# Two transformer blocks on one core: VectorE copies the head sums, and six places in the order of the queues change

**Profiler page.** How to read it: one execution, slowest core, us unless ns; L and a number is a source line. 1 busy time by engine, 2 the same in 40 slices (tenths; PEclk the granted TensorE clock), 3 DMA queues, 4 the chain that set the end, 5 groups by cost and what they waited for, 6 DMA issues and landing times.

```text
span 1073.5 us, 16740 instructions
## 1 busy us (share of the span) xinstructions
PE 1057.4 (99%) x6364; PEld 902.9 (84%) x6364; DVE 762.3 (71%) x1329; ACT 618.3 (58%) x1039; POOL 77.6 (7%) x96
## 2 busy tenths in 40 slices
PE   9999999999999999999999999999999999999997
PEld 7988888888888998888888888798988777989886
DVE  5889777677666889776776666777766667777564
ACT  6777744434436767654354345665757557657572
POOL 1110110000000110110000000003002000030120
PEclk9999999999999999999999999999999999999999
DMA  9854255555656634355546655544453455443531
GB/s 330 254 151 124 98 188 180 195 178 167 210 195 203 189 109 129 109 166 197 195 157 203 206 179 176 175 145 136 135 172 123 140 175 181 153 137 123 174 132 65
DMA packets 89183, 178.62 MB, mean 166 GB/s; under 512 B 8976, under 2 KB 20624, under 8 KB 89104
## 3 DMA queue, kind: packets, MB, share of 16 engines
q1 hardware_dynamic: 88384, 176.15, 50.6%
q10 hardware_dynamic: 720, 1.40, 0.4%
HBM read 176.48 MB, written 1.05 MB: 165 GB/s over the span
## 4 chain that ended last, share of the span: by engine, by line
PE 86%; DVE 7%; ACT 3%; issue 2%; DMA 0%; POOL 0%; DVEq 0%; POOLq 0%; ACTq 0%
PE bank L853 20%; PE bank L855 19%; PE bank L854 19%; PE bank L919 11%; PE bank L921 5%; DVE w_lo L1829 2%; PE bank L1007 2%; PE bank L956 2%; PE bank L1064 1%; PE bank L1041 1%; DVE vecs L1838 1%; PE bank L1083 1%; PE bank L1082 1%; PE bank L1030 1%; PE bank L1338 1%
## 5 line engine op out<-in xcount | busy, mean ns | idle before, releaser
L1829 DVE TENSOR_TENSOR w_lo<-raw,w_hi 128x1024 fp32r<-128x1024 f32 (+1 forms) x319 | 388.6, 1232 | 172.8 <-ACT w_hi L1409 170.8
L1409 ACT ACTIVATE w_hi<-raw 128x1024 fp32r<-128x1024 f32 (+1 forms) x319 | 330.7, 1052 | 176.6 <-PE bank L855 98.4
L919 PE MATMUL bank<-h_parts,w_hi 128*128 128x512 f32 x512 | 181.0, 397 | 0.3
L853 PE MATMUL bank<-h_parts,w_hi 128*128 128x256 f32 x512 | 149.2, 291 | 0.0
L854 PE MATMUL bank<-h_parts,w_hi 128*128 128x256 f32 x512 | 144.7, 283 | 0.0
L855 PE MATMUL bank<-h_parts,w_lo 128*128 128x256 f32 x512 | 144.7, 283 | 0.0
L921 PE MATMUL bank<-h_parts,w_lo 128*128 128x256 f32 x512 | 143.6, 280 | 0.0
L853 PE MATMUL bank<-w_hi,h_parts 128*128 128x512 f32 (+1 forms) x352 | 140.7, 400 | 2.4 <-DVE w_lo L1829 1.2
L855 PE MATMUL bank<-w_hi,h_parts 128*128 128x512 f32 (+1 forms) x352 | 136.0, 386 | 0.0
L854 PE MATMUL bank<-w_lo,h_parts 128*128 128x512 f32 (+1 forms) x352 | 135.9, 386 | 0.0
L919 PEld LDWEIGHTS bank<-h_parts,w_hi 128*128 128x128 f32 x512 | 96.1, 188 | 24.0 <-issue 1.3
(11 more groups left out here) (298 smaller groups left out, 1530.0 us busy)
## 6 DMA issues: line engine op xcount, KB each, us to landing
raw<-in_w_in SPq DMA_DIRECT2D x143, 512.0 KB, 3.9
raw<-in_w_ff SPq DMA_DIRECT2D x128, 512.0 KB, 4.3
raw<-in_w_out SPq DMA_DIRECT2D x40, 512.0 KB, 3.3
raw<-in_w_in SPq DMA_DIRECT2D x8, 404.0 KB, 4.7
xn<-in_cmp_w SPq DMA_DIRECT2D x8, 256.0 KB, 4.9
x_sb<-in_x SPq DMA_DIRECT2D x2, 512.0 KB, 8.9
mix<-in_cmp_w SPq DMA_DIRECT2D x4, 256.0 KB, 5.9
gain<-in_cmp_w SPq DMA_DIRECT2D x4, 256.0 KB, 5.4
```

Source lines behind the costliest of these rows:

```text
L853: pe.matmul(out_ap, s_hi, m_hi, start=start, stop=False, **kw)
L919: pe.matmul(ps[:, :].rearrange("p (a t) -> p a t", a=2), hi[:, kk, f], h_parts[:, :, k, :], start=k == 0, stop=False, skip_group_check=True)
L1409: act.activation(slot(w_hi, u), slot(raw, u), ACT.Copy).then_inc(hi_ready, 1)
L1829: dve.tensor_tensor(slot(w_lo, u), slot(raw, u), slot(w_hi, u).bitcast(F32), ALU.subtract)\
```

**Old kernel.**

| what | us |
|---|---|
| median of 3 runs | 1075.29 |
| lowest, highest | 1074.47, 1077.71 |
| the profiled execution | 1075.58 |
| its span, first to last instruction | 1073.5 |
| TensorE matmuls under way in the span | 1057.4 |

**Computes.**

```
for l in range(2):                       # first block
    h = rmsnorm(x, norm_mix[l]);  proj = h @ w_in[l]          # 1024 x 3476
    y_m = mlstm(...)   # 4 heads of 128: h = num / max(|den|, exp(-m)), then rmsnorm of h, times sigmoid(o)
    y_b = moba(...);  y_n = nsa(...)                          # 12 softmax heads in all ("att1")
    x = x + concat(y_m, y_b, y_n) @ w_out[l]
    x = x + relu(rmsnorm(x) @ w_ff1[l])**2 @ w_ff2[l]         # 1024 x 4096 x 1024
for l in range(2):                       # second block
    p = rmsnorm(x, g_pre) @ w_in_2[l]                         # 1024 x 6152
    lam = exp(sum(lv[0]*lv[1])) - exp(sum(lv[2]*lv[3])) + lambda_init
    ya = diff_attention(lam); yb = stick_breaking(...); yc = forgetting_attention(...)   # "diff", "stick", "fox"
    x = x + rms_norm(concat(ya, yb, yc) * silu(gates) @ w_out_2[l], g_post)
```

**Change tried.** The `h_num` copy of each head goes from ScalarE to VectorE, where it waits for both squares; ScalarE then waits for its own squares, too. In a tail, `at_unit` of the fourth accumulator becomes `first + 1` (it was `first + 3`), and that of the third norm turn `first + 2` (it was `first + 3`). The turn `mix_turn` 0 and, on VectorE alone, unit 6 of the out projection take one weight part less ahead. ff1's first two tiles use the banks 0, 1, 2, 5 and 3, 4, 6, 7. E (and N) come before T (and C) within a step. The dot products are made at the start of `forget_log`. The first two transfers of ScalarE are swapped.

```diff
--- before.py
+++ after.py
@@ -170,7 +170,7 @@
 
         for c, a in enumerate(order):
             step("tail", *name, a)
-            at_unit[(*name, "acc", a)] = first + 1 if c < 3 else len(units)
+            at_unit[(*name, "acc", a)] = first + 1
             if n is not None:
                 step("to_norm", *name, a, n)
                 if 1 <= c < 3:
@@ -178,6 +178,7 @@
                     at_unit[steps[-1]] = first + 1
         if n is not None:
             norm_turn(n, order[2] // 2, order[2] % 2)
+            at_unit[steps[-1]] = first + 2
 
     def columns_of(kind, h):
 
@@ -358,6 +359,7 @@
                 step("mlstm_end", l, 1, 1)
             if p == 30:
                 single(4, "mix_turn", 0, l, 0)
+                at_unit["mix_turn", 0, l, 0] -= 1
             if p == 31:
                 single(5, "mix_turn", 0, l, 1)
                 if l == 0:
@@ -366,7 +368,7 @@
 
         def ff1(t):
             for c in range(4):
-                use(("ff1", l, t, c), ((0, 1, 2, 4), (5, 6, 7, 3))[t][c] if t < 2 else 4 + c)
+                use(("ff1", l, t, c), ((0, 1, 2, 5), (3, 4, 6, 7))[t][c] if t < 2 else 4 + c)
             for q in range(4):
                 if t == 0 and q == 1:
                     norm_turn(2 * l + 1, 1, 1)
@@ -408,7 +410,7 @@
                 at_unit[steps[-1]] = first
             step("proj_tile", 1, l, 1)
 
-        LAGS = {"diff": (("V", 4), ("T", 3), ("C", 2), ("E", 1), ("S", 0)), "fox": (("V", 3), ("T", 2), ("E", 1), ("N", 1), ("S", 0))}
+        LAGS = {"diff": (("V", 4), ("E", 1), ("T", 3), ("C", 2), ("S", 0)), "fox": (("V", 3), ("E", 1), ("N", 1), ("T", 2), ("S", 0))}
 
         def side2(p):
             if p in (33, 48):
@@ -677,6 +679,7 @@
         exp_ready = sem("exp_ready")
         inverse_ready = {kind: sem(f"inverse_ready_{kind}") for kind in BY_FEATURE}
         weights_scaled = {kind: sem(f"weights_scaled_{kind}") for kind in BY_FEATURE}
+        h_squared = sem("h_squared")
         h_ms_ready, m_ms_ready, m_rstd_ready = sem("h_ms_ready"), sem("m_ms_ready"), sem("m_rstd_ready")
         diff_weights, diff_mixed = sem("diff_weights"), sem("diff_mixed")
         nsa_mixed, mlstm_mixed = sem("nsa_mixed"), sem("mlstm_mixed")
@@ -1465,8 +1468,8 @@
                         act.wait_ge(half_arrived, 16)
                         act.activation(slot(w_hi, u)[:, 0, :], slot(raw, u)[:, 0, :], ACT.Copy).then_inc(half_hi_ready, 1)
 
+            act.dma_start(gain_cols[:, :], norm_cols[:, :]).then_inc(gain_loaded, 16)
             act.dma_start(xT[:, 0:2, :], x_turned[0]).then_inc(xT_loaded[0], 16)
-            act.dma_start(gain_cols[:, :], norm_cols[:, :]).then_inc(gain_loaded, 16)
             act.dma_start(const[:, C_ID:C_ID + P], consts[:, C_ID:C_ID + P]).then_inc(ident_loaded, 16)
             act.preload_act_table_set(LOG_EXP)
 
@@ -1586,14 +1589,14 @@
 
                         h = s[3]
                         ps = src(s)
-                        link(act.activation(h_num[:, :, h, :], ps[:, 0:258].rearrange("p (i d) -> p i d", i=NT), ACT.Copy))
                         for i in range(NT):
                             ins = act.activation(sq_out[:, :], ps[:, 129 * i:129 * i + P], ACT.Square,
                                                  accum_out=h_ss[:, i, h:h + 1])
                             if i == 0:
                                 link(ins)
                             else:
-                                free(ins, s)
+                                ins.then_inc(h_squared, 1)
+                                act.wait_ge(h_squared, MH * l + h + 1)
                     elif kind == "att1":
                         if s[2:] == ("E", 10):
                             split_to(unit_no["proj", 0, l, PROJ1[6], 1] + SLOTS)
@@ -1978,7 +1981,7 @@
                 for s in timeline[0][l]:
                     kind = s[0]
                     if s in unit_no:
-                        split_to(unit_no[s] + AHEAD)
+                        split_to(unit_no[s] + (AHEAD - 1 if s == ("out", 0, l, "unit", 6) else AHEAD))
                     elif kind == "proj_tile":
                         split_to(unit_no["proj", 1, l, 0, 2] + s[3])
                     if kind == "first_parts":
@@ -2158,6 +2161,12 @@
                         dve.wait_ge(intra_masked, MH * l + h + 1)
                         free(dve.scalar_tensor_tensor(m_probs[:, h, :], ps[:, 0:384], M_SCALE, intra[:, h, :],
                                                       ALU.mult, ALU.mult), s)
+                    elif kind == "mlstm":
+
+                        h = s[3]
+                        ps = src(s)
+                        dve.wait_ge(h_squared, MH * l + h + 1)
+                        free(dve.tensor_copy(h_num[:, :, h, :], ps[:, 0:258].rearrange("p (i d) -> p i d", i=NT)), s)
                     elif kind == "att1":
                         if s[2] == "S":
                             if l == 0 and s[3] == 0:
@@ -2272,6 +2281,10 @@
                     elif kind == "forget_log":
 
 
+                        prod = o_tmp[:, 0:2 * HD].rearrange("p (a d) -> p a d", a=2)
+                        lv = lam_v[:, l, :, :].rearrange("p (a b) d -> p a b d", b=2)
+                        tt(prod, lv[:, :, 0, :], lv[:, :, 1, :], ALU.mult)
+                        dve.tensor_reduce(lam[:, 0:2], prod, AX.X, ALU.add).then_inc(lam_dots, 1)
                         f, e = rows[0:8, 2, :], rows[0:8, 1, :]
                         dve.scalar_tensor_tensor(e, f, -1.0, f, ALU.mult, ALU.min).then_inc(gate_abs, 1)
                         dve.wait_ge(gate_log, L + l + 1)
@@ -2287,10 +2300,6 @@
                                 link(ins)
                             else:
                                 ins.then_inc(a_ready, 1)
-                        prod = o_tmp[:, 0:2 * HD].rearrange("p (a d) -> p a d", a=2)
-                        lv = lam_v[:, l, :, :].rearrange("p (a b) d -> p a b d", b=2)
-                        tt(prod, lv[:, :, 0, :], lv[:, :, 1, :], ALU.mult)
-                        dve.tensor_reduce(lam[:, 0:2], prod, AX.X, ALU.add).then_inc(lam_dots, 1)
                         dve.wait_ge(lam_exp, l + 1)
                         tt(lam[:, 2:3], lam[:, 1:2], lam[:, 0:1], ALU.subtract)
                         link(dve.tensor_scalar(lam[:, 3:4], lam[:, 2:3], -LAM_INIT[l], None, ALU.add))
```

**After the run.** The kernel now needs 0.72% less time.

The changed kernel takes 1068.91 us (median of 4 runs, 1067.15 to 1069.75) beside 1076.07 for the kernel before on the same chip (4 runs, 1074.47 to 1077.71): a ratio of 0.9928, 95% interval 0.9916 to 0.9941, so 0.7% faster. The forecast of 1069.4 and its range hold it. The profiled execution took 1068.24 with a span of 1066.4, against 1075.58 and 1073.5 before: 7.1 of the span are gone, where the sum had said 5.9.

What follows compares the result with a forecast made beforehand. TensorE bounds the kernel (matmuls under way in 1057.4 of 1073.5 us), so only its waits can be won: 1.93 + 0.90 + 1.08 + 0.90 + 1.08 + 0 = 5.9, from 1075.29 to 1069.4 us; range 1067.6 to 1072.2.

Steps and rivals of the forecast that it cites:

- six kinds of stall: TensorE's waits for mixT_lo, mix L2193, x_sb L1884, arena L2207, POOL L1725 and most of w_lo go.
- Rival A: VectorE remains late: copies and waits eat the advance, 1.93 + 0.90 shrink to about 0.6; 1071.6 us, chance 0.19.
- B: Nothing arrives at the end: stalls won are given back later, or edits do not bear; 1072.4 to 1075.3 us, chance 0.12.
- C: More is won: the start's 0.4 stays and layer 0 keeps 0.63; 6.9 in all, 1068.4 us, chance 0.09.
- D: Slower: at steps 44 and 49 the transposes' evacuation stands behind 2.06 us of exponentials; 1078.7 us, chance 0.03.
- the start's: gain_cols loaded first: TensorE starts 0.4 us sooner but waits it back before the gate sums; 0 won.
- Banks: First ff2 unit: bank 3 is free 2.1 us sooner, so the arena stall goes in each layer; 1.08 us won.
- dots: Block 2's gates: dot products first let w_lo end 0.8 us sooner, ending a 0.45 stall in both layers; 0.90 won.
- fox: Fox step 49: exponentials before transposes let GpSimd start at about 825.1, ending TensorE's wait; 0.54 each, 1.08 us won.
- ff2 tails: VectorE adds the last accumulator quarter before two w_lo, ending the wait before the transposes; 0.45 each, 0.90 us won.
- layer 1's out projection: Head sums and out projection's start: no ff_params before its w_lo, so it keeps 0.38 + 0.80 = 1.18 us.
- Layer 0's out projection: Head sums and out projection's start: VectorE has no pause and runs ff_params, so only 0.75 us is won.

Runs made afterwards that it cites:

- head sums alone: Only the head copy moved from ScalarE to VectorE, with its semaphore, on the kernel before: 1076.36 us.
- ff_params later: The changed kernel with ff_params moved from layer 0's out projection to its fourth ff1 tile: median 1067.55 us, ratio 0.9918.
- head sums undone: The changed kernel with the head copy back on ScalarE: 1067.85 us.

**Why the prediction came out right, and where it did not.**

**Right by its mechanism.** The forecast was that six kinds of stall of TensorE end, each in two places, and that a new one appears in layer 0's tail; all of it is in the list of waits, and each part undone brought back its own stall. Rival A (VectorE remains late) holds for one place, layer 0. B is out. C was the closer in its first half: the start stays. D is out: the transposes' reader was never late.

**The wrong step** is the start's. "A saturated stream does not land sooner, so TensorE waits the 0.4 there instead: 0". The DMA engines are as full as before (share 1.05 from 12 to 21 us, for 1.03); but the wait that TensorE had ahead of its gate sums was that execution's. The weight part that ScalarE splits at 20.41 there comes at 19.32 after, at 19.30 with the old order of the loads, and in the repeat of the kernel before the gate sums have no wait. With the old order of the loads, three more profiles have them at 24.45 to 24.50 (a fourth lies at the half clock there, last section); the nine with the new order have them at 23.86 to 24.42, 24.14 on average. That is 0.34 sooner than those three and 0.41 sooner than the four with the one that the forecast read. The first exact matmul is sooner by as much on average, 7.13 for 7.55. So the 0.4 that was forecast for the first matmul is right and is kept, where the sum had 0: the gate sums sooner by the same amount was the sign of being wrong that the prediction had named. The wait was a fixed point read from one sample. That the table above has 0.56 at the start is this pair of executions.

The Trainium skill (DMA: Bandwidth & Descriptors, Anatomy of one DMA), whose figures are for another issue path, would as an estimate have had the 24 KB land in 2.1 us and the 256 KB in 2.6. Issued first and second, they took 3.2 and 3.9 here by the list of DMA issues:

```profile
xn<-in_x_turned ACTq DMA_DIRECT2D x1, 256.0 KB, 3.9
gain_cols<-in_norm_cols ACTq DMA_DIRECT2D x1, 24.0 KB, 3.2
```

**Terms that were too small, mostly by one cause.** Banks 1.31 for 1.08, dots 1.19 for 0.90, fox 1.21 for 1.08, ff2 tails 0.97 for 0.90, layer 1's out projection 1.35 for 1.18. I priced a stall at its idle time + 0.16. The rows at 136.49 and 136.82 show what was missing: the matmul behind a stall is 0.50 long in place of 0.39, and the next begins 0.33 behind it, not 0.23. So a stall before such a matmul costs its idle + 0.26. With 0.84 + 0.26 = 1.10 this is the 1.12 that moving ff_params won. The row at 133.13 had shown the 0.50 already. In the banks, the dots and at layer 1's mixT_lo five such stalls lack 0.10 each, 0.5 of the 0.69 that these terms were short of; the rest isn't accounted for row by row. The stalls of the tails, of fox and of mix end at transposes, where the rule from 512 columns says nothing; the tails and fox were short by 0.2 in all.

**Layer 0's out projection** was too large, 0.51 for 0.75. VectorE's second factors begin at 124.65. TensorE is 0.62 ahead there, so this is 125.27 in before's terms, 0.51 sooner than 125.78 and not 0.75: the copies are 0.43 and not 0.41, and from the start of the last two to the second factors it takes 1.02 (123.63 to 124.65), not 0.82. The first factors come 0.3 sooner, not 0.4. The reasoning held in its main point, that a reordering takes no work off VectorE in layer 0: head sums alone won 0.54 there, and the mix_turn edits nothing. The forecast wait of 0.5 to 0.8 came out at 0.84.

**Fox and dots** ran as worked out. GpSimd begins at 819.80, where TensorE is 5.11 ahead, so at 824.91 in before's terms; the forecast was 825.1. The w_lo at the gate begins at 670.91, against 671.07 in the kernel with the dot products undone, which was 0.84 ahead there: 1.0 sooner, for the 0.8 forecast.

**What the median does not tell.** The two medians of this pair lie 7.2 apart, and the sum said 5.9: it lacked 0.9 in the sizes of stalls and 0.6 at the start (of which some 0.4 is the edit's), and had 0.2 too much in layer 0. The forecast time is closer than that, 0.5, because the kernel before ran 0.8 above the median that the sum started from. That closeness is luck. That the time lies in the range is no evidence for each term; the stretches are.

**What to carry to other kernels.**

Where one in-order engine (here VectorE) serves several deadlines, moving one of its operations up only pays if it has a pause before the next deadline: layer 1 had one and kept 0.85, layer 0 had ff_params in it and kept nothing of that edit, until ff_params was moved too. Don't let a term rest on a wait that depends on when a transfer lands unless a second profile of the same kernel has it too. And judge an edit of less than 1 us by the distance between the same two matmuls in both traces, not by the span.

**What the runs showed of the hardware.**

**A half clock after a short idle.** In four of the fourteen profiles (head sums alone, ff_params later, tail undone, mix_turn undone) TensorE's granted clock falls for a few us near 860, behind three waits within 6 us (0.2, 1.1 and 0.5, in the trace before from 856 to 862), and the matmuls then stand 0.43 apart in place of 0.23. The windows of the kernel before and of the one with the head sums alone (PE, PEld, DVE, ACT, POOL busy, granted clock, DMA share, GB/s):

```profile
862.50:866.00 3.50, 3.50 (x17) 2.79 (x16) 3.11 (x8) 3.50 (x9) 0.82 (x2) 1.00 0.53 157
```

```profile
862.50:866.00 3.50, 3.50 (x11) 2.75 (x10) 2.64 (x7) 3.11 (x6) 1.17 (x3) 0.58 0.50 154
```

In the same 3.5 us 17 matmuls become 11. A mean of 0.58 says that most of the window ran at the lower level, 1.2 GHz (0.50) and not 2.4, and it costs 1.6 us, more than any row of the table above is worth. The other ten have the same three waits there and keep 1.00; what decides between them these runs don't show. Once, in the kernel before with ff_params moved, it came at the start, after 1.9 us of idle: 0.66 from 6 to 11 us, and the gate sums at 25.53.

**Two paces of the ff1 tiles.** A pair of a 512-column and a 256-column matmul takes 0.347 us in some ff1 tiles and 0.353 in others, a whole tile at a time, at the full clock in both. Which tiles have which changes from execution to execution of any of the kernels. It is 0.2 us a tile. The kernel before and its own repeat differ by 0.6 less in layer 0's ff1 tiles and 0.9 more in layer 1's, and with the head sums undone the tiles take 0.3 and 0.9 less than in the changed kernel, which is why that kernel had the shorter span. What sets the pace these runs don't show.
